# Turning attention probabilities of one layer on VectorE instead of TensorE, with another order of the score columns

**Trace summary.** The page is one execution under the profiler, slowest core; times in us unless marked ns, Lnnn a source line. Parts: engine busy times, 40 slices in busy tenths (PEclk is TensorE's granted clock), DMA queues, the critical chain, the costliest instruction groups (busy, mean ns, idle before and its releaser), DMA issues.

```text
span 2465.2 us, 32147 instructions
## 1 busy us (share of the span) xinstructions
PE 2458.4 (100%) x11360; PEld 2039.8 (83%) x11360; DVE 1723.4 (70%) x2633; ACT 1206.7 (49%) x1593; POOL 59.7 (2%) x81
## 2 busy tenths in 40 slices
PE   9999999999999999999999999999999999999999
PEld 8888888888888888888888888888888888888777
DVE  7766786666666665667867666666666566789886
ACT  6454555444444444445554544444444444555774
POOL 1000000000000000000220000000000000100000
PEclk9999999999999999999999999999999999999999
DMA  7555556666666655557545665666665555755454
GB/s 245 183 176 179 176 173 196 195 194 191 194 193 191 194 194 191 195 169 216 165 143 174 194 195 188 196 195 192 192 193 195 192 195 193 223 185 166 150 185 157
DMA packets 284588, 463.17 MB, mean 188 GB/s; under 512 B 18237, under 2 KB 101135, under 8 KB 283976
## 3 DMA queue, kind: packets, MB, share of 16 engines
q1 hardware_dynamic: 282224, 453.64, 57.5%
q0 software_dynamic: 1984, 8.14, 1.0%
q10 hardware_dynamic: 280, 0.08, 0.0%
HBM read 459.65 MB, written 2.14 MB: 187 GB/s over the span
## 4 chain that ended last, share of the span: by engine, by line
PE 95%; DVE 3%; ACT 1%; issue 1%; POOL 0%; DVEq 0%; ACTq 0%; POOLq 0%
PE PG L262 85%; PE PG L238 3%; PE PG L237 1%; DVE ws L214 1%; DVE cacc L1557 1%; PE PO L902 1%; PE PS L845 1%; PE PS L888 0%; PE PG L250 0%; PE PG L271 0%; ACT ws L208 0%; PE PG L1334 0%; PE PS L846 0%; PE PO L903 0%; DVE pT L1227 0%
## 5 line engine op out<-in xcount | busy, mean ns | idle before, releaser
L214 DVE TENSOR_TENSOR ws<-raw,ws 128x1024 fp32r<-128x1024 f32 x859 | 1053.3, 1228 | 668.6 <-ACT ws L208 661.8
L262 PE MATMUL PG<-ws,hs 128*128 128x512 f32 x6336 | 1455.3, 390 | 0.1
L208 ACT ACTIVATE ws<-raw 128x1024 fp32r<-128x1024 f32 x859 | 908.8, 1059 | 1063.6 <-PE PG L262 989.1
L262 PEld LDWEIGHTS PG<-ws,hs 128*128 128x128 f32 x6336 | 1184.8, 188 | 245.8 <-issue 0.3
L262 PE MATMUL PG<-ws,fs 128*128 128x512 f32 x2112 | 479.0, 389 | 0.0
L262 PEld LDWEIGHTS PG<-ws,fs 128*128 128x128 f32 x2112 | 396.4, 188 | 82.3
L262 PE MATMUL PG<-ws,os 128*128 128x512 f32 x1104 | 253.7, 390 | 0.2 <-DVE ws L214 0.2
L262 PEld LDWEIGHTS PG<-ws,os 128*128 128x128 f32 x1104 | 206.5, 188 | 43.2 <-DVE ws L214 0.6
L608 DVE STREAM_TRANSPOSE turnb<-qst 32x256 f32<-32x256 f32 x352 | 153.3, 436 | 7.2
L238 PE MATMUL PG<-hs,ws 128*128 128x512 f32 x368 | 128.9, 393 | 0.0
L1557 DVE SCALAR_TENSOR_TENSOR cacc<-hc,convw,cacc 128x256 f32<-128x256 f32 x232 | 100.1, 488 | 0.0
(11 more groups left out here) (322 smaller groups left out, 922.3 us busy)
## 6 DMA issues: line engine op xcount, KB each, us to landing
raw<-in_w_gate SPq DMA_DIRECT2D x176, 512.0 KB, 3.5
raw<-in_w_up SPq DMA_DIRECT2D x176, 512.0 KB, 3.5
raw<-in_w_down SPq DMA_DIRECT2D x176, 512.0 KB, 3.6
raw<-in_even_w_in SPq DMA_DIRECT2D x128, 256.0 KB, 3.0
raw<-in_w_in SPq DMA_DIRECT2D x52, 512.0 KB, 3.4
raw<-in_odd_w_in SPq DMA_DIRECT2D x44, 512.0 KB, 3.5
raw<-in_even_w_in SPq DMA_DIRECT2D x32, 512.0 KB, 3.8
raw<-in_even_w_out SPq DMA_DIRECT2D x32, 512.0 KB, 4.7
```

Source lines behind the costliest of these rows:

```text
L208: e.activation(ws[j % RING][:, :, 0, :], raw[:, j % RING], ACT.Copy).then_inc(s_hi, 1)
L214: e.tensor_tensor(w[:, :, 1, :], raw[:, j % RING], w[:, :, 0, :].bitcast(F32), ALU.subtract).then_inc(s_lo, 1)
L262: ins = e.matmul(out[:, b, :], x_, w[:, kk, :, h, :], start=first and kk == 0 and n == 0, stop=last and kk == 1 and n == 2)
```

**Timings so far.**

| what | value |
|---|---|
| time, median of 3 (lowest to highest) | 2467.67 us (2466.76 to 2467.9) |
| profiled execution, its span | 2465.2 us |
| TensorE products, busy | 2458.4 us (100%) |
| VectorE busy | 1723.4 us (70%) |
| ScalarE busy | 1206.7 us (49%) |
| DMA queue of the weights, share of 16 engines | 57.5% |
| granted TensorE clock, all slices | full speed |

**Task.**

```python
def one_chunk(args):        # 64 queries; keys up to the end of their chunk
    s = jnp.einsum('bqhd,bkhd->bhqk', qc, kb) * scale + bias
    s = jnp.where(valid, s, NEG)
    p = jax.nn.softmax(s, axis=-1)
    return jnp.einsum('bhqk,bkhd->bqhd', p, vb)
...
mix = jnp.concatenate([oa, ob], axis=-1) @ even_w_out[e]
```

**Modification.** For the four A pairs, TensorE's transposes and ScalarE's copies go; VectorE transposes the scaled probabilities in 16 blocks of 32 rows, each instruction covering both heads and three column ranges, from SBUF straight to `pT`. They stand in four groups of four, at the places shown in `pair_steps`. The scores of an A pair wait for the maxima of the pair before instead of for `pT`. In all stages that use this layout, the scores of the first 128 tokens now stand in columns 0 to 127 and those of the later ones in columns 128 to 383, so that a transpose needs no change of order; B pairs keep TensorE and ScalarE.

```diff
+    late_rows, early_rows = slice(P, 384), slice(0, P)
+
     def scores(e, p, j, q, k, deps=lambda: None):
         deps()
-        w(e, p + "pT", j)
+        w(e, p + "mx" if p == "A" else p + "pT", 4 * j if p == "A" else j)
         for h in (0, 1):
-            e.matmul(PS[:, h, 0:S], q(h, 1), k(h), start=True, stop=True)
-            ins = e.matmul(PS[:, h, S:384], q(h, 0), k(h)[:, 0:P], start=True, stop=True)
+            e.matmul(PS[:, h, late_rows], q(h, 1), k(h), start=True, stop=True)
+            ins = e.matmul(PS[:, h, early_rows], q(h, 0), k(h)[:, 0:P], start=True, stop=True)
...
         w(e, p + "S", j + 1)
-        w(e, p + "T", j)
+        if p != "A":
+            w(e, p + "T", j)
...
-            for dst, src in ((0, S), (P, 0), (S, P)):
-                ins = e.transpose(PS[:, h, dst:dst + P], ts[:, h, src:src + P], ident[:])
+            for c in (0, P, S):
+                ins = e.transpose(PS[:, h, c:c + P], ts[:, h, c:c + P], ident[:])
...
         def T_(e, pp, j):
-            flips(e, pp, j, (0, 1) if pp == "A" else (0,))
+            flips(e, pp, j, (0,))
+
+        def turn_probs(e, j, part):
+
+            if part[0] == 0:
+                w(e, "An", 4 * j + 4)
+                w(e, "AO", j)
+            for n in part:
+                r, c = 32 * (n // 4), 32 * (n % 4)
+                ins = e.transpose(pT[c:c + 32].rearrange("p h (t s) -> p h t s", s=P)[:, :, :, r:r + 32], ts[r:r + 32].rearrange("p h (t s) -> p h t s", s=P)[:, :, :, c:c + 32])
+            if part[-1] == 15:
+                ins.then_inc(sem("ApT"), 1)
...
         def pt_(e, pp, j):
-            flipped(e, pp, j, slice(0, 2) if pp == "A" else slice(0, 1))
+            flipped(e, pp, j, slice(0, 1))
...
             if name == "pe":
                 put(at, g, 4, 0, lambda: S_(e, pp, j))
-                if number(pp, j) < 7:
-                    put(at, g, 4, 5 if number(pp, j) > 4 else 4, lambda: T_(e, pp, j))
+                if pp == "B" and j < 3:
+                    put(at, g, 4, 5 if j else 4, lambda: T_(e, pp, j))
                 if pp == "A":
                     put(at, g, 4, 6, lambda: V_(e, pp, j))
             elif name == "act":
                 put(at, g, 4, 1, lambda: exps(e, pp, j))
-                if number(pp, j) < 7:
-                    put(at, g, 4, 5 if number(pp, j) > 4 else 4, lambda: pt_(e, pp, j))
+                if pp == "B" and j < 3:
+                    put(at, g, 4, 5 if j else 4, lambda: pt_(e, pp, j))
...
                 put(at, g, 4, 1, lambda: max_(e, pp, j), early=True)
                 put(at, g, 4, 2, lambda: soft(e, pp, j))
                 if pp == "A":
+                    for n in range(4):
+                        put(at, g, 4, 3 + n // 2, lambda n=n: turn_probs(e, j, range(4 * n, 4 * n + 4)), early=n % 2 == 0)
                     put(at, g, 4, 7, lambda: out_lo(e, pp, j, 2 * j))
```

More of the change, by code:

```diff
@@ L858, in maxima @@
         for h in (0, 1):
-            for c, (src, m) in enumerate(((slice(0, S), m1(h)), (slice(S, 384), m0(h)))):
+            for c, (src, m) in enumerate(((late_rows, m1(h)), (early_rows, m0(h)))):
                 e.tensor_tensor_reduce(out=ts[:, h, src], in0=PS[:, h, src], in1=m, scale=1.0, scalar=init(h), op0=ALU.add,
@@ L868, in exps @@
         for h in (0, 1):
-            for c, src in enumerate((slice(0, S), slice(S, 384))):
+            for c, src in enumerate((late_rows, early_rows)):
                 n = 2 * h + c
@@ L1726, in d_S @@
         g = n // 4
-        for q, k, dst in ((slice(P, S), slice(0, S), slice(0, S)), (slice(0, P), slice(0, P), slice(S, 384))):
+        for q, k, dst in ((slice(P, S), slice(0, S), late_rows), (slice(0, P), slice(0, P), early_rows)):
             for h in (0, 1):
```

**After the run.** Change in run time: +0.61%.

| | before | after |
|---|---|---|
| time, median of 4 | 2467.45 us | 2482.14 us |
| lowest to highest | 2466.76 to 2467.9 | 2482.03 to 2482.61 |
| span of the profiled execution | 2465.2 us | 2480.0 us |
| VectorE busy | 1723.4 us | 1746.5 us |

The ratio after to before is 1.0061, with a 95% interval of 1.0048 to 1.0073: the kernel is 14.7 us slower. VectorE's 23.1 us more of busy time are, to half a microsecond, the 64 new turns of 369 ns (23.6 us).

The account below looks back on a forecast made before the run. TensorE was taken to set the time where the change acts; waits of 2 x 4.65 + 2 x 1.1 us less 2.3 us for removed transposes made 9.2 us more: 2476.5 us predicted, within 2470.5 to 2481.5 us.

Parts of the forecast that it names:

- What the transposes on TensorE were worth: Six transposes leave TensorE per pair of heads; by the next product's start, four pairs give back 4 x 0.57 = 2.3 us.
- The new turns: Sixteen block transposes a pair on VectorE, 192 elements a row: about 0.37 us each, 1.48 us for four.
- The wait at the mix: TensorE waits for VectorE's last turned block: 4.65 us in the second and fourth pair, some 1.1 us in the others.
- the sum: Whole kernel: waits of all four pairs less the transposes removed, 2 x 4.65 + 2 x 1.1 - 2.3 = 9.2 us more.
- nothing behind wins such a wait back: On TensorE after the mix: a wait there is not recovered later, so it counts in full, 4.65 or 1.1 us.
- The weight splits: Two splits of 1.23 us in VectorE's queue before the last turned block; running four units ahead, no wait of their own.

**Why the prediction had the mechanism right and the size wrong.**

The kernel became slower because TensorE, which is busy without a gap here before the change, now waits at the product of probabilities and values (the mix) of each of the four pairs of heads until VectorE has turned the last block: 1.47, 5.01, 1.43 and 5.02 us, 12.9 us in all, of which the 24 transposes taken from TensorE give back 4 x 0.57 = 2.3 us; and because its granted clock is halved after each of the two 5 us waits, which costs another 3.8 us. 12.9 - 2.3 + 3.8 = 14.4 us of the 14.7 us measured; counted by the starts of the products it is 10.8 + 3.8 + 0.1 = 14.7 us. The long waits are those of the second and fourth pair, the crowded ones, in which VectorE also turns the queries and keys of the next pair. The prediction had the waits and the transposes and came to 9.2 us; it had nothing for the clock.

- **What the transposes on TensorE were worth** was read from the start of the next product, 0.57 us for six, and not from their recorded 272 ns each, and that was nearly right. With the mix moved two units later the first pair waits for nothing, and from its scores to those of the second pair TensorE takes 94.91 - 48.67 = 46.24 us, against 95.44 - 48.51 = 46.93 us before, 0.69 us less. A wait costs as much more than the trace lists, since idle time counts from the recorded end of the last product, and in the unbroken stream the next one starts 0.16 us ahead of that (113.80 against 113.96 us before the change); the two nearly cancel. The Trainium skill, "VectorE: DVE Perf Modes", section "Rules for kernel authors", advises TensorE for a transpose of 128 x 128 where a destination in PSUM will do. The traces agree: six such transposes took 0.57 us of TensorE, the same probabilities on VectorE 1.51 + 3.04 + 1.53 = 6.1 us.
- **The new turns**, VectorE's sixteen block transposes a pair, were predicted at 0.37 us each and took 369 ns.
- **The wait at the mix** was predicted by adding up what stands in VectorE's queue before the last turned block: 4.65 us for the crowded pairs and about 1.1 us for the others. It was 5.0 and 1.45 us. In the second pair VectorE took, from the scaled probabilities to the last turn, 119.93 - 107.68 = 12.25 us, predicted 11.94; its instructions were 12.10 us and small gaps between them the rest, and 0.09 us more pass until the mix starts. This term was too small by 12.9 - 11.5 = 1.4 us in all.
- **The step that failed** is that the sum priced a wait at its own length, as if TensorE went on afterwards at full speed ("nothing behind wins such a wait back" was right, but there was a loss behind it too). In the stretch after the first 5 us wait the granted clock was 0.50, 1.2 instead of 2.4 GHz, and the mix took 2.55 us instead of 1.23; from that mix to the next pair's scores 2.16 us were lost, and behind the second 5 us wait 1.62 us. With 20 useless products put into each long wait the mix started as late, the clock stayed at 1.00 and the kernel took 2478.15 us, 11.0 us over before where the change has 14.7: the 3.7 us regained are the clock. The Trainium skill, "TensorE: Matmul & The Clock Gate", Part 1, says that the clock has two levels and falls to the lower one when the engine idles; by that rule a long wait costs more than itself, and the trace agrees (granted clock 0.50 behind both 5.0 us waits). Of the 5.5 us by which the sum was short, 3.8 are this term and 1.4 the waits; without the 3.8 us the time would have been 2478.3 us, inside the range that ended at 2481.5.
- **The weight splits**, VectorE's part in preparing each unit of weights, were expected to cause no wait of their own. In the changed kernel none is listed, while TensorE stands at the mix. With the mix two units later one split was 0.7 us late and the next pair's queries and keys 2.1 us in each crowded pair, and the kernel took 2472.78 us. So the mix is only where the shortage shows: it is VectorE's queue that is too long where two pairs meet. With VectorE turning only the two pairs that meet no other, the kernel took 2469.14 us, 2.0 us over before; 12.7 of the 14.7 us belong to the crowded pairs.
- **The layout** of the score columns costs nothing: with the new columns alone the kernel took 2466.89 us, beside 2467.17 us before.

Left open: no kernel was run in which VectorE turns the probabilities of a crowded pair ahead of the next pair's queries and keys. Whether that order would only move the wait to those queries and keys, as the later mix did, is not shown.

**What to carry to other kernels.**

Before moving work from the limiting engine to one with idle time on average, lay the helper's queue out over the stretch where the work must be ready: VectorE was 70% busy over the span, but before one product it owed four groups of turned blocks, two splits and two groups of the next pair's turns: 12.25 us from the scaled probabilities on, where TensorE reached that product after 115.01 - 107.68 = 7.3 us. Price what leaves the limiting engine by the start of its successor, and price a wait of TensorE as the wait plus what the products behind it lose if the granted clock falls. Moving the consumer later helps only until the helper's next debt falls due.

**What the runs showed of the hardware.**

In the changed kernel waits of 1.4 to 1.5 us left TensorE's granted clock at its full level (1.00 in the stretch from 148.2 us), and both waits of 5.0 us were followed by half of it (0.50 from 120.0 and from 199.7 us on). With the mix moved two units later, two waits of 2.1 us came out differently. Both stood behind a wait of 0.7 us one unit earlier; the first was followed by slow scores (1.18 us for the first line against 0.70) and the second was not, as timeline and granted clock of that kernel show:

```profile
122.61 1.18 PE L847 MATMUL PS<-qk 128*128 128x256 f32 x2 [2.12 <-DVE qk L943]
...
198.28 0.70 PE L847 MATMUL PS<-qk 128*128 128x256 f32 x2 [2.07 <-DVE qk L943]
```

```profile
122.50:125.20 2.70, 2.58 (x9) 2.23 (x9) 2.67 (x4) 0.00 (x0) 0.00 (x0) 0.54 0.45 150
198.20:199.70 1.50, 1.42 (x9) 1.32 (x10) 1.47 (x3) 0.00 (x0) 0.00 (x0) 1.00 0.76 291
```

In the second of these views the granted clock is the third number from the end. So in one execution the same kind of wait cost its own length once, and once 1.73 us more; what decides between the two is not shown. The ten executions of this kernel spread over 5 us, from 2471.34 to 2476.31 us, and the longer ones had the lower mean clock: the five with 0.999 had spans of 2469.5 to 2470.7 us, the three with 0.998 of 2471.3 to 2471.9, the two with 0.997 of 2472.8 and 2473.6. The spread thus goes with the clock; which waits were followed by the slow clock is seen in one execution only.
